# Moving the last pair's sums, one weight sum and two low parts at the start of a blocked down-projection

### What is the reference?

```python
D_MODEL = 1024; D_FF = 2816
def _conv_ffn(h, hist, w_in, w_dw, b_dw, w_down):
    gu = h @ w_in
    g, u = gu[..., :D_FF], gu[..., D_FF:]
    ...
    full = jnp.concatenate([hist, g], axis=1)
    gc = _causal_dwconv(full, w_dw, b_dw)
    return (jax.nn.silu(gc) * u) @ w_down, full[:, -(FFN_CONV_WIDTH - 1):]
```

### What was edited?

VectorE: `first_block_sums` is split in two. The first sum stays ahead of the last unit's values; the second (`S2W`) of set 0 goes behind them. `pair_sums` of the last pair moves from behind the eighth addition of set 0 to directly behind that second sum, ahead of all additions. GpSimd: in set 0 the two low parts of operand 2 move behind the low part of weight unit 2, which waits for the second weight sum.

```diff
                 minus_hi(l, e, 0, raw_quad(quad(l, e, 1)[0]))
                 minus_hi(l, e, 1, raw_quad(quad(l, e, 0)[0]))
+                pool.wait_ge(s_us, 4 * (l * LSETS + e) + 2)
+                minus_hi(l, e, 2, unit(1, n + 2, WF))
                 if s == 0:
                     operand_lo(l, 0, 2)
-                pool.wait_ge(s_us, 4 * (l * LSETS + e) + 2)
-                minus_hi(l, e, 2, unit(1, n + 2, WF))
                 minus_hi(l, e, 3, S2W)
...
-                def first_block_sums(s):
+                def first_block_sum(s):
...
                     v.tensor_tensor(unit(1, n + 2, WF), a21, a22, ALU.add).then_inc(s_us, 1)
+
+                def second_block_sum(s):
+
+                    e = FA + s
+                    n, before = NU * e, 4 * (l * LSETS + e)
+                    a11 = raw_of(e, 0)
                     dve.wait_ge(s_us, before + 1)
                     dve.wait_ge(s_ul, l * UL + n - NU + (3 if s == 0 else 4))
                     v.tensor_tensor(S2W, unit(1, n + 2, WF), a11, ALU.subtract).then_inc(s_us, 1)
...
                             if s + 1 < NSET:
-                                first_block_sums(s + 1)
-                        elif s == 0 and r == 7:
-                            pair_sums(FT - 1)
+                                first_block_sum(s + 1)
+                                second_block_sum(s + 1)
...
                     if f + 1 == FT:
-                        first_block_sums(0)
+                        first_block_sum(0)
                     values(f)
+                second_block_sum(0)
+                pair_sums(FT - 1)
                 for s in range(NSET):
                     block_set(s)
```

More of the change, by code:

```diff
@@ L1650, in last_weight_sums @@
                     v.tensor_tensor(unit(1, n + 5, WF), a12, S2W, ALU.subtract).then_inc(s_us, 1)
-                def first_block_sums(s):
+                def first_block_sum(s):
                     e = FA + s
-                    n, before = NU * e, 4 * (l * LSETS + e)
-                    a11, a21, a22 = raw_of(e, 0), raw_of(e, 2), raw_of(e, 3)
+                    n = NU * e
+                    a21, a22 = raw_of(e, 2), raw_of(e, 3)
                     if s == 0:
```

### Where does the old version spend its time?

The page is one execution under the profiler, slowest core; times in us unless marked ns, Lnnn a source line. Parts: engine busy times, 40 slices in busy tenths (PEclk is TensorE's granted clock), DMA queues, the critical chain, the costliest instruction groups (busy, mean ns, idle before and its releaser), DMA issues. The chain is left out here.

```text
span 2331.3 us, 41546 instructions
## 1 busy us (share of the span) xinstructions
PE 2211.9 (95%) x16514; PEld 2152.6 (92%) x16514; DVE 1624.0 (70%) x2089; ACT 876.9 (38%) x1542; POOL 967.8 (42%) x639
## 2 busy tenths in 40 slices
PE   6999988999999999899999989899899999989997
PEld 6999987998999999899989967799899999989997
DVE  4755655378767677888664598737876776778875
ACT  5211115144444444443230078503444444443424
POOL 2235330324444444565434234333344444456551
PEclk9999996999999999999999989999999999999998
DMA  7323322212323223654322120011223232355422
GB/s 222 73 57 80 75 71 76 55 39 76 119 87 116 90 87 109 213 159 139 113 72 57 33 66 1 19 46 37 87 91 107 81 115 87 119 187 182 146 60 84
DMA packets 234416, 217.58 MB, mean 93 GB/s; under 512 B 19121, under 2 KB 192961, under 8 KB 233375
## 3 DMA queue, kind: packets, MB, share of 16 engines
q1 hardware_dynamic: 227051, 205.67, 29.4%
q10 hardware_dynamic: 7176, 9.27, 1.5%
HBM read 150.64 MB, written 53.54 MB: 88 GB/s over the span
## 5 line engine op out<-in xcount | busy, mean ns | idle before, releaser
L2507 PE MATMUL PS<-H,W 128*128 128x344 f32 x3312 | 536.6, 323 | 8.4 <-DVE H L1153 3.5
L2507 PEld LDWEIGHTS PS<-H,W 128*128 128x128 f32 x3312 | 528.7, 190 | 11.6 <-issue 6.2
L2551 PE MATMUL PS<-H,W 128*128 128x258 f32 x3840 | 477.0, 283 | 7.8 <-POOL W L853 4.5
L2551 PEld LDWEIGHTS PS<-H,W 128*128 128x128 f32 x3840 | 468.4, 189 | 8.9 <-DVE WK L1485 5.1
L853 POOL TENSOR_TENSOR W<-WF,W 128x512 fp32r<-128x512 f32 x180 | 256.2, 1433 | 410.1 <-DVE WK L1640 153.6
L2611 PE MATMUL PS<-OP,W 128*128 128x258 f32 x2784 | 343.0, 285 | 23.9 <-DVE X L1700 13.2
L2611 PEld LDWEIGHTS PS<-OP,W 128*128 128x128 f32 x2784 | 339.6, 191 | 26.3 <-issue 22.5
L853 POOL TENSOR_TENSOR W<-RAW,W 128x512 fp32r<-128x512 f32 x150 | 209.9, 1404 | 211.0 <-ACT W L2088 193.6
L822 POOL CAST W<-RAW 128x1024 fp32r<-128x1024 f32 x52 | 76.6, 1472 | 523.1 <-issue 236.8
L1700 DVE TENSOR_TENSOR X<-PS,X 128x516 f32<-128x516 f32 x280 | 191.9, 690 | 71.8 <-PE PS L2611 58.9
L2551 PE MATMUL PS<-TS,W 128*128 128x258 f32 x1920 | 237.3, 283 | 0.0
(11 more groups left out here) (292 smaller groups left out, 3360.1 us busy)
## 6 DMA issues: line engine op xcount, KB each, us to landing
RAW<-in_ffn_w_in SPq DMA_DIRECT2D x280, 128.0 KB, 2.9
OPF<-mid_spill SPq DMA_DIRECT2D x116, 258.0 KB, 4.3
mid_spill<-X SPq DMA_DIRECT2D x40, 516.0 KB, 3.9
RAW<-in_ffn_w_down SPq DMA_DIRECT2D x140, 128.0 KB, 2.9
RAW<-in_conv_w_pw SPq DMA_DIRECT2D x48, 256.0 KB, 4.2
mid_spill<-WK SPq DMA_DIRECT2D x20, 516.0 KB, 5.6
PB<-GS SPq DMA_DIRECT2D x128, 64.0 KB, 2.0
RAW<-in_attn_w_qkv SPq DMA_DIRECT2D x24, 256.0 KB, 3.9
```

Source lines behind the costliest of these rows:

```text
L2507: last = matmul(PS[:, 3 * side + c, 0:CH], W[:, slot, wp, k * P:(k + 1) * P], H[:, hp, k, c * CH:(c + 1) * CH], start=(k == 0 and q == 0), ...
L2551: last = matmul(PS[:, 2 * slot + c, 0:QC], unit(wp, w0)[:, j * P:(j + 1) * P], operand(hp, j)[:, c * QC:(c + 1) * QC], start=(opened and j ...
```

### How fast was the old version?

| what | value |
|---|---|
| time, median of three | 2330.38 us |
| profiled execution, its own time | 2333.13 us |
| its span | 2331.3 us |
| granted TensorE clock, mean | 0.974 |
| PE busy | 2211.9 us (95%) |
| DVE busy | 1624.0 us (70%) |
| POOL busy | 967.8 us (42%) |
| ACT busy | 876.9 us (38%) |

### What did the forecast say?

At the hand-over TensorE was taken to wait on VectorE, and in set 1 on the reload of X. The reload's +0.8 us per layer gave nearly +1.6 us, at most that much less: 2331.0 us, range 2327.0 to 2335.5.

### Did it help?

The edit hardly moved the run time (+0.26%).

The changed kernel took 2337.51 us (median of 20 runs, 2330.41 to 2347.93) beside 2331.05 us for the kernel before (20 runs, 2322.74 to 2342.70): a ratio of 1.0026, 95% interval 1.0013 to 1.0038. That is about 6 us slower. Here is the head of the page after; the profiled execution itself took 2337.56 us at a mean granted clock of 0.973.

What follows compares the result with a forecast made beforehand.

Steps and rivals of the forecast that it cites:

- within 0.2%: Whole kernel: time stays within 0.2% of the kernel before, chance 0.82, beside faster 0.08 and slower 0.10.
- strongest slow case: Set 0: later additions and GpSimd's later low parts hold TensorE throughout, about 3 us per layer, 2336.5 us; slower had chance 0.10.
- About 2.07 us should come back: Hand-over to block sets: VectorE's two low parts return from 3.36 towards 1.29 us once GpSimd's work moves behind the second weight sum.
- The additions were to start about 2.5 us later: Set 0: moved weight sum and pair sums cost 0.65 + 4.6 us, values end 2.7 earlier, so additions into X start 2.5 later.
- not by 2.7: Hand-over in layer 0: the values TensorE waits for end about 2.7 us earlier, from 2.07 and 0.65 us gained.
- not 4.6: Pair sums on VectorE ahead of the additions: about 4.6 us from first start to last end beside a busy GpSimd.
- So the reload, which gates TensorE in set 1, moves by about +0.8 us: SyncE's queue, per layer: stores reached 2.5 us later, less their 1.7 us wait for pair sums, so reload about 0.8 us later.
- Less at most that much where layer 1 waits longer: SyncE's stores in layer 1: a longer wait there could make the delay smaller than nearly +1.6 us over two layers.

### Why the prediction missed

The prediction was 2331.0 us, within 2327.0 to 2335.5, with "within 0.2%" likeliest; the kernel took 2337.51 us beside 2331.05. It had a strongest slow case of 2336.5 us, close to what was measured, but by another path.

**The main cause.** The part of X that was spilled to HBM is reloaded by SyncE behind the last pair's stores, and from set 1 on (a set is 14 products of 12 matmuls) VectorE adds products to it. This reload is issued 3.6 us later in layer 0 and 4.2 us later in layer 1, counted from the layer's first block product, and the additions of set 1, and TensorE with them, wait for it: the sixth product of set 1 starts 6.7 us later in the two layers together. With the pair's stores issued ahead of all fourteen loads and the reload ahead of the eight operand loads, the kernel took 2328.55 us, with both stalls of TensorE in set 0 still there. With the reload left late and TensorE kept at work through these stalls, the sixth product still started 5.6 us later than before. With the pair sums alone put back the kernel took 2330.41 us. So it is the move of the pair sums that costs, and mainly by way of the reload.

**What held, and what cancelled.** "About 2.07 us should come back" from VectorE's low parts when GpSimd's stand later: they fell from 3.36 to 1.29 us. The additions were to start about 2.5 us later: in layer 0 they started 10.40 us after the first block product instead of 7.95, in layer 1 only 1.7 us later. That layer 0 met the 2.5 is partly luck: TensorE's wait for the values fell by 2.1 us and not by 2.7, and the pair sums took 4.1 us (947.22 to 951.29) and not 4.6. The Trainium skill ("SBUF — State Buffer", section "SBUF: two separate sides") says that a VectorE operation with two SBUF inputs and a GpSimd operation that reads SBUF lock a shared pair of ports against each other for a whole instruction. The trace agrees: pair sums took 1.65 to 1.78 us with GpSimd at work and 0.69 where VectorE began first, while the addition at 951.21, which reads PSUM, took 0.68 beside GpSimd's low parts.

**The step that failed** is "So the reload, which gates TensorE in set 1, moves by about +0.8 us". The sum was 2.5 us of later arrival at the stores, less the 1.7 us that SyncE had waited for the pair sums. The time from the stores to the reload was carried over as it had been. For the stores' issue the sum came out, +0.7 us, again partly by luck: the third weight sum, which releases the loads, moved by 3.2 us and not 2.5, and the issue of the eight operand loads took 0.9 us less. But the reload waits for the stores from X to land, and from the first store's issue to the reload's it took 8.9 us instead of 6.0 in layer 0 and 8.4 instead of 4.5 in layer 1. In the kernel before, the DMA engines were full through that pause of 1.7 us (share 1.01, where 1 is all 16 busy, at 378 GB/s) with transfers issued ahead; the stores from X, issued after it, landed after a median 5.1 us. Now they are issued straight behind the loads and landed after 7.8 us, and SyncE's wait for them grew from 2.8 to 5.5 us. With the stores issued ahead of the loads the median was 3.4 us. The pause taken off was thus paid back at the landing: from the first weight load's issue to the reload's it took 16.5 us before and 16.9 after, and the reload moved by the whole delay of the third weight sum, 3.2 us, and a little more. "Less at most that much where layer 1 waits longer" failed in the same way: there a pause of 3.3 us went and the stores went out only 0.3 us later, yet the reload 4.2 us. The third weight sum was 2.5 us later there, and from the first weight load to the reload it took 17.4 us instead of 15.7.

**The slow case** was put down to TensorE being held through set 0. It was held: waits of 3.4 and 1.7 us, then products at half clock until almost 961 us. But with TensorE kept at work through these waits the kernel still took 2334.67 us and the sixth product of set 1 started only 1.1 us earlier over both layers, since TensorE then waited 3.1 us instead of 1.8 for the addition behind the reload. That path was mostly hidden behind the other one, and that its price came close to the measured time is luck.

**What stays open.** That the loads ahead of the stores delay their landing rests on the landing times in four orders of issue (7.8 us straight behind the loads, 5.1 after a pause of 1.7 us, 4.0 after one of 4.3 us with the pair sums put back, 3.4 ahead of the loads) and on the full DMA engines in the pause, not on a run that took the loads away and left all else. Why the path from the loads to the reload grew by 1.7 us in layer 1 and by 0.4 in layer 0 is not shown. TensorE's stalls cost 1.1 us by the traces and 2.8 by the medians with the late reload, 1.7 and 3.8 with the early one; the runs do not pin this down further.

### What carries over to other kernels?

A wait in the queue of DMA issues is not yet a cost that can be taken off: where the transfers ahead fill the DMA engines in the meantime, as in the pause here, an earlier issue can end in a longer wait at the landing. Sum a store-then-reload chain by landings, not by issues. And when work moves ahead of a sum that releases loads, look for what stands behind those loads in the same queue: here a reload that TensorE waited for could go ahead of eight of them, which, with the stores ahead of them all, took the kernel from 2337.51 to 2328.55 us.

### What did the runs show that was not expected?

TensorE's own loss was larger than its waits. After an idle 3.4 us the granted clock stood at 0.50 (1.2 GHz) for almost 9 us, a second wait of 1.7 us among them: 12 matmuls took 2.92 us instead of about 1.5. In layer 1 the same 2.92 us came in set 1, behind a wait of 3.51 us. Repeating two products in the gaps kept the clock at 1.00 in set 0, though it added 48 matmuls per layer; together with the early reload it gave the fastest kernel here, 2324.77 us, 0.29% below the kernel before.
